# A hybrid state-space, mLSTM and feed-forward layer on eight cores: prefix norm with nine x buffers, and a last down block by segments

**Profiler page.** One profiled execution on the slowest core, in us unless ns is written; L12 is line 12 of the kernel. 1 busy time (PEld: TensorE's weight loads), 2 busy tenths in 40 slices (PEclk: granted clock), 3 DMA queues, 4 the chain that ended last, 5 costly groups with the idle time before them and its releaser, 6 DMA issues.

```text
span 2926.8 us, 44882 instructions; the slowest of 8 cores (2897.1 to 2926.8 us)
## 1 busy us (share of the span) xinstructions
PE 2637.6 (90%) x16837; PEld 1522.8 (52%) x16837; DVE 1468.3 (50%) x1925; ACT 965.2 (33%) x1935; POOL 154.6 (5%) x298
## 2 busy tenths in 40 slices
PE   6899999998788899788778799999999999899995
PEld 6455555554355566454445545455555555466663
DVE  5564567543356655443355533566666666411113
ACT  2362346432255555243434422322322322200000
POOL 0000000000000000000000000000000000000000
PEclk9899999999899999898889999999999999999997
DMA  8473464378944434579897757544443443245444
GB/s 196 88 171 58 113 138 94 65 199 220 237 118 93 94 81 107 136 204 220 232 216 194 182 156 196 122 72 71 75 70 69 71 74 64 65 90 105 89 85 148
DMA packets 124843, 371.47 MB, mean 127 GB/s; under 512 B 32804, under 2 KB 49836, under 8 KB 112446
## 3 DMA queue, kind: packets, MB, share of 16 engines
q0 software_dynamic: 42048, 152.37, 31.0%
q1 hardware_dynamic: 71926, 197.31, 21.7%
q10 hardware_dynamic: 10656, 18.91, 2.5%
HBM read 426.43 MB, written 94.46 MB: 178 GB/s over the span
## 4 chain that ended last, share of the span: by engine, by line
PE 68%; DMA 14%; DVE 9%; issue 4%; ACT 3%; SPq 2%; DVEq 0%; ACTq 0%; POOL 0%; POOLq 0%
PE ps L509 34%; PE ps L1045 12%; PE ps L520 9%; DVE arena L1426 4%; DVE arena L1429 4%; DMA s_C<-arena 4%; DMA s_ssd<-arena 4%; PE ps L778 3%; PE ps L948 2%; PE ps L617 2%; DMA arena<-st_ssd 1%; DMA arena<-vsp 1%; DMA arena<-xpre 1%; DMA arena<-st_C 1%; SPq L2098 1%
## 5 line engine op out<-in xcount | busy, mean ns | idle before, releaser
L509 PE MATMUL ps<-arena 128*128 128x512 bf16 (+3 forms) x6816 | 1129.7, 326 | 1.5 <-ACT arena L1375 1.5
L509 PEld LDWEIGHTS ps<-arena 128*128 128x128 bf16 x6816 | 571.7, 98 | 546.0 <-issue 10.3
L1429 DVE SCALAR_TENSOR_TENSOR arena<-arena,pps 128x1184 f32<-128x1184 f32 (+5 forms) x309 | 436.7, 1417 | 242.3 <-ACT arena L1398 81.8
L520 PE MATMUL ps<-arena 128*114 128x512 bf16 (+2 forms) x2208 | 528.8, 392 | 3.8 <-ACT halo_s L1186 2.0
L1426 DVE TENSOR_TENSOR arena<-arena 114x456 bf16<-114x456 f32 (+17 forms) x398 | 358.1, 920 | 296.8 <-ACT arena L1237 115.8
L520 PEld LDWEIGHTS ps<-arena 128*114 128x114 bf16 (+2 forms) x2208 | 288.9, 134 | 193.1 <-issue 29.1
L1426 DVE TENSOR_TENSOR arena<-arena,ps 128x384 f32<-128x384 f32 (+4 forms) x185 | 158.1, 869 | 393.3 <-PE ps L1045 262.2
L1045 PE MATMUL ps<-arena 128*128 128x384 bf16 x2112 | 344.7, 327 | 8.2 <-DVE arena L1426 8.2
L1426 DVE TENSOR_TENSOR arena<-ps,arena 128x1026 f32<-128x1026 f32 (+8 forms) x256 | 198.2, 804 | 204.3 <-PE ps L509 69.5
L1997 POOL DMA_DIRECT2D arena<-wu x290 | 153.0, 528 | 2711.0 <-PE ps L509 1057.0
L1045 PEld LDWEIGHTS ps<-arena 128*128 128x128 bf16 x2112 | 207.0, 98 | 145.9 <-issue 9.9
(11 more groups left out here) (239 smaller groups left out, 1936.3 us busy)
## 6 DMA issues: line engine op xcount, KB each, us to landing
arena<-wu POOLq DMA_DIRECT2D x290, 512.0 KB, 5.5
arena<-st_ssd SPq DMA_DIRECT2D x16, 1024.0 KB, 7.7
s_ssd<-arena SPq DMA_DIRECT2D x16, 1024.0 KB, 11.3
arena<-st_C SPq DMA_DIRECT2D x16, 1024.0 KB, 7.9
s_C<-arena SPq DMA_DIRECT2D x16, 1024.0 KB, 11.4
arena<-xres SPq DMA_DIRECT2D x16, 577.0 KB, 9.4
h1s<-arena SPq DMA_DIRECT2D x16, 577.0 KB, 8.6
arena<-h1s SPq DMA_DIRECT2D x16, 577.0 KB, 6.7
```

The source lines that it names most:

```text
L509: m = e.matmul(bank(b0 + si)[:, 0:n], lhsT=w[:, kc * 128:kc * 128 + 128], rhs=src[:, kc, o:o + n], start=kc == 0, stop=kc == KC - 1)
L520: m = e.matmul(out[0:L, :], lhsT=src[:, kc, off:off + L], rhs=w[:, (kc % 4) * 512:(kc % 4) * 512 + 512], start=kc == 0, stop=kc == KC - 1)
L1429: return e.scalar_tensor_tensor(out=out, in0=a, scalar=s, in1=b, op0=op0, op1=op1).then_inc(s_dve, dve(*ev))
```

**Timings so far.**

| what | value |
|---|---|
| time, median of 3 | 2930.9 us (2927.24 to 2938.51) |
| profiled execution: its time, span of its slowest core | 2928.34 us, 2926.8 us |
| spans of the 8 cores | 2897.1 to 2926.8 us |
| TensorE busy | 2637.6 us (90%) |
| VectorE busy, ScalarE busy, GpSimd busy | 1468.3 us (50%), 965.2 us (33%), 154.6 us (5%) |
| first of 40 slices (73 us): TensorE busy, DMA engines busy, GB/s | 6 tenths, 8 tenths, 196 |
| 45 to 60 us: DMA share, GB/s | 0.97, 222 |
| first 100 us: SyncE's DMA queue (12.75 MB) | 44.8% of the 16 engines' time |
| first 100 us: the weights' DMA queue (4.68 MB, nine units) | 28.9% of the 16 engines' time |
| one x tile: norm weight multiply, reciprocal, multiply by it (VectorE) | 2.08, 0.88, 2.09 us |
| first matmul of the first large prefix block starts | 85.72 us |
| last run of down matmuls (L1045): start, length | 2754.70 us, 134.55 us |

**Reference program.**

```python
def rmsnorm(x, w):
    xf = x.astype(jnp.float32)
    r = lax.rsqrt(jnp.mean(xf * xf, axis=-1, keepdims=True) + EPS)
    return (xf * r).astype(x.dtype) * w

def hybrid_layer(h, seg_lens, states, params):
    ...
    u = rmsnorm(h, norm1_w) @ w_in
    z, xBC, dt_raw, q, k, v, i_raw, f_raw, o_raw = jnp.split(u, IN_SPLITS, axis=-1)
    ...                      # SSD scan and mLSTM scan over the segments
    h = h + jnp.concatenate([y_ssd, y_ml], axis=-1) @ w_out
    up = rmsnorm(h, norm2_w) @ w_up
    up, ffn_new = causal_dwconv(up, ffn_buf, ffn_conv_w, ffn_conv_b)
    gate, val = jnp.split(up, 2, axis=-1)
    h = h + (jax.nn.silu(gate) * val) @ w_down
    ...
y_prompt = rmsnorm(hp, final_norm_w)[:, N_META:]
y_sample = rmsnorm(hs, final_norm_w)
```

**Patch.** Four places are touched. Prefix norm: nine x buffers in place of three, all loads issued in a row; the multiply by the norm weight is made by GpSimd, between the issues of the first nine weight units; VectorE adds the upper half of the squares to the lower, and TensorE sums 8 products instead of 16. The waits for gate weights and constants come after the second tile's sum, and the exponential of `Alog` after the norm. Second norm: the sum over channels stands inside the first up block, which starts on the first 15 channel groups. Up to down: block 0 starts before the last `gT` is written, and the banks are swapped. Last down block: it runs segment by segment, with square, sum, root, 16 products and 16 stores for each segment.

```diff
@@ -466,7 +469,7 @@
 
         def xin_v(i):
             L = nm_src(i)[0]
-            return vf(xin[i % 3], KC * L).rearrange("p (k t) -> p k t", k=KC)
+            return vf(xin9[i] if i < 9 else xin[i % 3], KC * L).rearrange("p (k t) -> p k t", k=KC)
 
         def sq_v(i):
             L = nm_src(i)[0]
...
@@ -487,11 +490,11 @@
             def nm(i):
                 L = nm_src(i)[0]
                 if i < 9:
-                    e.wait_ge(s_act, at["nm_sq", i])
+                    e.wait_ge(s_dve, at["nm_half", i])
                     if i >= 2:
                         e.wait_ge(s_act, at["nm_rt", i - 2])
-                    for kc in range(KC):
-                        m = e.matmul(bank(6 + i % 2)[:, 0:L], lhsT=o2k, rhs=sq_v(i)[:, kc, :], start=kc == 0, stop=kc == KC - 1)
+                    for kc in range(KC // 2):
+                        m = e.matmul(bank(6 + i % 2)[:, 0:L], lhsT=o2k, rhs=sq_v(i)[:, kc, :], start=kc == 0, stop=kc == KC // 2 - 1)
                 else:
                     e.wait_ge(s_dve, at["nm_red", i])
                     if i > 9:
...
@@ -539,6 +540,9 @@
                 e.matmul(bank(5)[0:LP, 432 + i:433 + i], lhsT=rbt[i % 2][0:1, 0:LP], rhs=onesf[0:1, 0:1], start=True, stop=True).then_inc(s_pe, pe("rcol", i))
             for i in range(9):
                 nm(i)
+                if i == 1:
+                    e.wait_ge(s_gw, at["gw"])
+                    e.wait_ge(s_cb, at["cb"])
                 if i >= 1:
                     pgates(i - 1)
             pgates(8)
...
@@ -1014,14 +1018,17 @@
                 if j >= 2:
                     e.wait_ge(s_dve, at["hm", j - 2])
                 chan_block("p", 16 + j, 0, ygM, SEG_T, 3 * (j % 2), ("p2", j))
-            e.wait_ge(s_dve, at["acc2", 15])
-            for si, (o, n) in enumerate(SEG_T):
-                if si == 0:
-                    e.wait_ge(s_dve, at["hm", 14])
-                m = e.matmul(bank(si)[:, 0:n], lhsT=o2k, rhs=acc2[:, o:o + n], start=True, stop=True)
-            m.then_inc(s_pe, pe("n2"))
-
-            e.wait_ge(s_act, at["xn2", 15])
+            def n2_sum():
+                e.wait_ge(s_dve, at["acc2", 15])
+                for si, (o, n) in enumerate(SEG_T):
+                    m = e.matmul(bank(si)[:, 0:n], lhsT=o2k, rhs=acc2[:, o:o + n], start=True, stop=True)
+                m.then_inc(s_pe, pe("n2"))
+
+            def last_xn2():
+                e.wait_ge(s_act, at["xn2", 15])
+
+            e.wait_ge(s_dve, at["hm", 15])
+            e.wait_ge(s_act, at["xn2", 14])
             for j in range(44):
                 for gv in range(2):
                     b0 = 3 * ((gv + 1) % 2)
...
@@ -1029,17 +1036,28 @@
                         e.wait_ge(s_dve, at["up_in", j - 1, gv])
                     elif gv == 1:
                         e.wait_ge(s_act, at["r2"])
-                    chan_block("up", 2 * j + gv, 0, xn2, SEG_T, b0, ("up", j, gv))
-
-            e.wait_ge(s_dve, at["gT", 43])
-            for j in range(16):
-                b0 = 3 * (j % 2)
+                    chan_block("up", 2 * j + gv, 0, xn2, SEG_T, b0, ("up", j, gv), {8: n2_sum, 15: last_xn2} if (j, gv) == (0, 0) else None)
+
+            def nf_sum(si):
+                o, n = SEG_Y[si]
+                e.wait_ge(s_dve, at["accs", 15, si])
+                e.matmul(bank(3 + si)[:, 0:n], lhsT=o2k, rhs=accf[:, o:o + n], start=True, stop=True).then_inc(s_pe, pe("nf", si))
+
+            e.wait_ge(s_dve, at["gT", 42])
+            for j in range(15):
+                b0 = 3 * ((j + 1) % 2)
                 if j >= 2:
                     e.wait_ge(s_dve, at["h2", j - 2])
+                elif j == 1:
+                    e.wait_ge(s_dve, at["up_in", 43, 1])
+                else:
+                    e.wait_ge(s_dve, at["up_in", 43, 0])
                 for kc in range(44):
                     i = 44 * j + kc
                     if i % 16 == 0:
                         unit("dn", i // 16)
+                    if i == 43:
+                        e.wait_ge(s_dve, at["gT", 43])
                     w = ring[SLOT["dn", i // 16]]
                     for si, (o, n) in enumerate(SEG_Y):
                         m = e.matmul(bank(b0 + si)[:, 0:n], lhsT=w[:, (i % 16) * 128:(i % 16) * 128 + 128], rhs=gT[kc][:, o:o + n], start=kc == 0, stop=kc == 43)
...
@@ -1048,10 +1066,19 @@
                     elif kc == 43:
                         m.then_inc(s_pe, pe())
                 at["dn", j] = pe.n
-            e.wait_ge(s_dve, at["accf", 15])
+            e.wait_ge(s_dve, at["h2", 13])
             for si, (o, n) in enumerate(SEG_Y):
-                m = e.matmul(bank(si)[:, 0:n], lhsT=o2k, rhs=accf[:, o:o + n], start=True, stop=True)
-                m.then_inc(s_pe, pe("nf", si))
+                for kc in range(44):
+                    i = 660 + kc
+                    if si == 0 and i % 16 == 0:
+                        unit("dn", i // 16)
+                    if si and kc == 24:
+                        if si == 1:
+                            e.wait_ge(s_dve, at["h2", 14])
+                        nf_sum(si - 1)
+                    m = e.matmul(bank(si)[:, 0:n], lhsT=ring[SLOT["dn", i // 16]][:, (i % 16) * 128:(i % 16) * 128 + 128], rhs=gT[kc][:, o:o + n], start=kc == 0, stop=kc == 43)
+                m.then_inc(s_pe, pe("dn15", si))
+            nf_sum(2)
 
 
         def act_prog(e):
...
@@ -1405,17 +1435,28 @@
                 e.activation(out=caf[0][:, 0:CW2 - 2], in_=caf[0][:, 0:CW2 - 2], func=AF.Silu).then_inc(s_act, act("g_silu", j))
 
             e.activation(out=rsm[:, 0:1], in_=rsm[:, 1:2], func=AF.Exp).then_inc(s_act, act())
-            for j in range(16):
-                for si, (o, n) in enumerate(SEG_Y):
-                    e.wait_ge(s_dve, at["h2", j])
-                    if (j, si) != (0, 0):
-                        e.wait_ge(s_dve, at["accs", j if si else j - 1, (si - 1) % 3])
-                    e.activation(out=sqf, in_=h2[j][:, o:o + n], func=AF.Square).then_inc(s_act, act("sqf", j, si))
-            for si, (o, n) in enumerate(SEG_Y):
+            def sq_f(j, si):
+                o, n = SEG_Y[si]
+                e.wait_ge(s_dve, at["h2s", si] if j == 15 else at["h2", j])
+                if (j, si) != (0, 0):
+                    e.wait_ge(s_dve, at["accs", j if si else j - 1, (si - 1) % 3])
+                e.activation(out=sqf, in_=h2[j][:, o:o + n], func=AF.Square).then_inc(s_act, act("sqf", j, si))
+
+            def r_f(si):
+                o, n = SEG_Y[si]
                 e.wait_ge(s_pe, at["nf", si])
-                e.activation(out=accf[:, o:o + n], in_=bank(si)[:, 0:n], func=AF.Ln, bias=EPS).then_inc(s_act, act())
+                e.activation(out=accf[:, o:o + n], in_=bank(3 + si)[:, 0:n], func=AF.Ln, bias=EPS).then_inc(s_act, act())
                 own()
                 e.activation(out=accf[:, o:o + n], in_=accf[:, o:o + n], func=AF.Exp, scale=-0.5).then_inc(s_act, act("rf", si))
+            for j in range(15):
+                for si in range(3):
+                    sq_f(j, si)
+            sq_f(15, 0)
+            sq_f(15, 1)
+            r_f(0)
+            sq_f(15, 2)
+            r_f(1)
+            r_f(2)
 
 
         def dve_prog(e):
...
@@ -1438,6 +1479,10 @@
                 L, dst = nm_src(i)
                 x_ = xin_v(i)
                 e.wait_ge(s_act, at["nm_sq", i])
+                if i < 9:
+                    s_ = vf(sqb[i % 2], KC * L)
+                    tt(s_[:, 0:8 * L], s_[:, 0:8 * L], s_[:, 8 * L:16 * L], ALU.add, "nm_half", i)
+                    return
                 if i >= 9:
                     if i >= 11:
                         e.wait_ge(s_pe, at["nm_ps", i - 2])
...
@@ -1454,6 +1499,8 @@
                 e.wait_ge(s_act, at["nm_rt", i])
                 if i == 9:
                     e.wait_ge(s_pe, at["pk", 17])
+                elif i < 9:
+                    e.wait_ge(s_pool, at["nm_w", i])
                 recip(rbt[i % 2][:, 0:L], rbt[i % 2][:, 0:L])
                 own()
                 tt(dst, x_, rbt[i % 2][:, 0:L].unsqueeze(1).to_broadcast([128, KC, L]), ALU.mult, "nm_xn", i)
...
@@ -1483,15 +1530,17 @@
                     own()
                 stt(AL[:, :, 0:32], DT, -1.0, Alog[0:L].unsqueeze(1).to_broadcast([L, NC, 32]), ALU.mult, ALU.mult, "al", tag)
 
-            e.wait_ge(s_par, at["params"])
-            e.wait_ge(s_act, at["Aexp"])
+            nm_a(0)
+            for i in range(9):
+                if i < 8:
+                    nm_a(i + 1)
+                nm_b(i)
+            own()
             for i in range(2):
                 e.memset(cbufP[i][:, 0:3], 0.0).then_inc(s_dve, dve("cpad"))
-            for i in range(9):
-                nm_a(i)
-                nm_b(i)
 
             gate_in("p", gP, LP, 9, bank(5)[0:LP, 0:432])
+            e.wait_ge(s_act, at["Aexp"])
             copy(gP["RC"][0:LP, :], bank(5)[0:LP, 432:441], "rcols")
             gate_al("p", gP, LP, 9, masked=True)
 
...
@@ -1977,10 +2026,27 @@
```

(70 more changed lines are left out.)

1 line of the change is left out of this document (removed).

**Effect.** New time over old: 0.9924, so faster.

| | before | after |
|---|---|---|
| time, median of 4 | 2931.2 us | 2908.4 us (2903.0 to 2912.5) |
| ratio | 1 | 0.9924, 95% interval 0.9910 to 0.9939 |
| profiled execution: time, span of its slowest core | 2928.34 us, 2926.8 us | 2909.86 us, 2908.3 us |

The change takes away 22.8 us where 36.5 were forecast. 2908 us lies inside the range of 2880 to 2914 us, 14 us above the forecast.

The account below looks back on a forecast made before the run. The prediction took the kernel to be bound by TensorE for most of its span, busy for 90% of it. The savings 16 + 7.5 + 4 + 9 = 36.5 us gave 2894 us, range 2880 to 2914 us.

Parts of the forecast that it names:

- Prefix norm: At the start, nine x buffers queue all loads; the large matmuls start near 69 instead of 85.7 us: 16 us.
- Second norm: Before the second norm TensorE waited 4.6 us for acc2; the sum inside the first up block saves about 4.
- Start of the down blocks: At the up to down boundary, starting block 0 on finished gT tiles removes about 7.5 of TensorE's 8.2 us wait.
- Last block: After the last down matmul, working by segments lands the last store near 2917 instead of 2926.8 us: 9 us.
- The forecast's first sentence: Over the whole kernel, TensorE is busy for 90%, so savings where it lacks large matmuls reach the end almost fully.

**Why the prediction was right in direction and too high in size.**

The forecast was 2894 us, from four terms: 16 us at the start, 4 at the second norm, 7.5 at the start of the down blocks and 9 at the end. Measured were 2908.4 us against 2931.2 before. Two of the four terms, 20 of the 36.5 us, brought nothing that could be measured at the end. With the other two as forecast the time would have been 2914.7 us, just outside the stated range; that the measured time lies inside is owed to a last block that gained more than was forecast, so that is in part luck.

**Main cause of the measured gain.** It is the last block by segments together with the early start of the down blocks. With these two parts alone the kernel took 0.9913 of the time of before (interval 0.9881 to 0.9944), the whole change 0.9924 (0.9910 to 0.9939). In the mean of the cores the stretch from the first down matmul to the end falls from 383.9 to 370.6 us, and the gap ahead of it from +6.3 to -2.1 us.

**Start of the down blocks, 7.5 us forecast: right.** The step let the first down block start on the gT tiles (the products of gate and value) that were ready. TensorE's wait of 8.2 us for the last gT tile is gone, and the gap shrank by 8.4 us.

**Last block, 9 us forecast: right in mechanism, sized too small.** It ran norm, products and stores of the last block segment by segment. It brought 13.3 us. The last product was placed 22 us behind the last down matmul (2911 and 2889 us) and ended 22.4 us behind it. The term that was off is the stores: rows of 384 tokens were taken to be the limit at the end, some 6 us behind the products; the DMA engines kept up, each store landed 2.1 to 3.0 us behind its issue, and the last one 3 us behind the last product. What sets the tail now is VectorE: 48 products of 532 ns, 20.2 of whose 25.6 us lie behind the last down matmul.

**Second norm, 4 us forecast: wrong, this step failed.** The step took TensorE's wait of 4.6 us for the sum of squares as a cost on the path. It was covered by another wait: ScalarE must wait for the 16 stores of the residual tiles before it takes the root, and in before this wait (9.6 us on the slowest core) ran beside TensorE's first up block, so that four cores did not wait for it at all and the other four 3.0 to 10.9 us. In the whole change TensorE gets there earlier and waits on all eight cores, 7.7 to 16.8 us, 13.0 in the mean. ScalarE's wait for the stores on the slowest core, before and then in the whole change (in us, times, longest):

```profile
ACT L1385 <- DMA hms<-arena: 9.6, 1, 9.6
```

```profile
ACT L1415 <- DMA hms<-arena: 17.3, 1, 17.3
```

With the second norm's part alone the kernel took 1.0003 of the time of before (0.9971 to 1.0035), too wide an interval to exclude 4 us; but the stretch from the last square to the last convolution tap was 713.4 us, against 708.8 to 711.5 in three kernels without the part. With ScalarE's wait put behind the logarithm in the whole change, TensorE's wait for the logarithm was gone and that stretch fell from 715.5 to 707.9 us, which shows that the landing of the stores is the bound.

**Prefix norm, 16 us forecast: wrong, this step failed three times.** First, it started from the slowest core, whose first large matmul came at 85.7 us; the mean of the cores is 79.7, and the slowest core at the start need not be so at the end. Second, it put nine GpSimd multiplies of 4 to 5 us beside VectorE at no cost to VectorE. GpSimd's multiply does take 3.3 us alone and 4.0 in the mean, but in the mean VectorE's multiply goes from 2.09 to 3.30 us beside it and its half sum from 1.12 to 2.15, which eats the whole offload: 20.1 us more over nine tiles, where 18.8 us of work were moved away. With the norm weight back on VectorE the large matmuls start at 72.5 us; with GpSimd at 76.7; before at 79.7. The VectorE operations in question have both inputs in SBUF. By the Trainium skill, page "SBUF — State Buffer", section "Who interferes with whom", such an instruction contends with a GpSimd instruction that reads SBUF, as both use one shared read interface; the trace agrees with that rule, and the reciprocal with its one input stays at 0.87 us. The section calls the shared ports an exclusive lock, and the single instructions bear that out: VectorE's multiply takes either 2.09 us (27 of 72 times) or 4.20 to 4.53 us (45 times), never anything between; one that started at 27.93 us, inside a GpSimd multiply that ended at 30.18, ended at 32.13, and where VectorE was first GpSimd's multiply took 5.21 us instead of 3.28. Third, it let every us saved at the start reach the end. The lead of 3 us, and that of 7 us with VectorE's multiply, are whole at about 300 us and down to 1 us at 500 us, in the issue times of the weights. For the 3 us this is within the spread of kernels with the same code (3 to 4 us). For the 7 us it is not: in the 100 us behind 300 us TensorE was idle 3.0 us longer (7.7 against 4.7) and busy 4.0 us longer with the same matmuls (96.0 against 92.0), at a granted clock of 0.93 against 0.97. What made it so stays open. With the prefix part alone the kernel took 0.9998 of the time of before (0.9985 to 1.0011).

The forecast's first sentence, that the savings would reach the end almost in full as TensorE is busy for 90% of the span, is the common root. It held for the two parts at the end, behind which no other wait took the gain back, and for neither of the two ahead of them.

**What to carry to other kernels.**

A wait that the profile shows on the busiest engine is worth its length only if no other engine's longer wait ends just behind it; before moving work ahead, look at what the next instruction waits for on the other engines, above all for a store that guards a buffer. Time saved early need not reach the end: here a lead of 7 us at 300 us was one of 1 us at 500 us, while what was saved in the last two stages arrived whole. So follow a lead through the later stages, by the issue times of the weights for one, before counting it. Work moved to GpSimd beside VectorE operations with two SBUF inputs is not free: count what it adds to VectorE's own instructions (here 20.1 us for 18.8 moved away).

**What the runs showed of the hardware.**

**The store rate goes with the distance of the neighbour core.** In the burst of the residual stores the DMA engines are fully busy before and after, but what they move differs. Windows of before, core 4, whose neighbour core 5 reaches the same point 27 us later: start:end, length, busy times, granted clock, DMA share, GB/s:

```profile
1786.40:1796.40 10.00, 9.88 (x61) 5.07 (x61) 2.72 (x2) 2.31 (x2) 0.53 (x1) 1.00 1.03 325
1796.40:1806.40 10.00, 8.28 (x50) 4.15 (x49) 4.08 (x3) 2.31 (x2) 1.05 (x2) 1.00 1.04 344
```

The whole change, core 4, whose neighbour is 6.6 us away; the last three rows follow behind its first up block:

```profile
1796.20:1806.20 10.00, 10.00 (x63) 5.10 (x61) 2.72 (x2) 2.31 (x2) 0.53 (x1) 1.00 1.04 250
1806.20:1816.20 10.00, 8.31 (x51) 4.13 (x49) 4.08 (x3) 2.32 (x3) 1.05 (x2) 1.00 1.04 268
...
1831.20:1836.20 5.00, 0.00 (x0) 0.00 (x0) 0.00 (x0) 0.00 (x0) 0.00 (x0) 0.50 0.85 203
1836.20:1841.20 5.00, 2.09 (x7) 0.96 (x8) 0.92 (x1) 3.70 (x4) 0.00 (x0) 0.50 0.06 16
1841.20:1846.20 5.00, 5.00 (x22) 2.22 (x21) 3.04 (x4) 1.71 (x4) 0.00 (x0) 0.67 0.00 0
```

In before the two pairs that were 27 us apart (cores 0 and 1, 4 and 5) needed 17 to 18 us from the last square to the first tap; the other four cores needed 21 to 29, and in the whole change all needed 21 to 30. The distance is not all of it: in the whole change cores 0 and 1 were 24 us apart and still needed 26.9 and 20.9 us. The Trainium skill, page "HBM Reference", section "Specifications (TRN2)", says that the two cores of a pair share the bandwidth of their memory; in direction the trace agrees. It puts the share of each at about 358 GB/s; here core 4 moved 250 and 268 with both in the burst, and 325 and 344 with its neighbour far off. No run forced the distance between the cores, so this is read from the traces and not shown by an edit.

**A wait also costs clock.** In the last three rows above TensorE stood for 12.6 us, the granted clock fell to 0.50 (1.2 GHz of 2.4), and the matmuls behind the wait ran at 0.50 and 0.67. In before the three cores on which TensorE waited longest for the landing (2, 6 and 7: 3.4 to 10.9 us) needed 689.1 to 689.5 us from the first to the last tap and the other five 686.7 to 687.5: about 2 us on top of the wait itself.
